# Mixer: one gate-and-value pair ahead of k and v, convolution taps one a step, half of the output projection among the last attention blocks

### What does this kernel compute?

```python
def hybrid_mixer(x, w_in, sc_conv_w, attn_sink, cc_conv_w, cc_conv_b, cc_ln_g, cc_ln_b, w_out):
    z = x @ w_in
    sc_b, sc_c, sc_h, q, k, v, cc_a, cc_gate = jnp.split(z, IN_OFFSETS, axis=-1)
    y_sc = sc_b * depthwise_conv(sc_c * sc_h, sc_conv_w)          # 3 taps
    q, k = rope(q), rope(k)                                       # 8 q heads, 2 kv heads, 64 wide
    y_att = banded_window_attention(q, k, v, attn_sink)           # blocks of 128, window 128
    u = cc_a * jax.nn.sigmoid(cc_gate)
    u = depthwise_conv(u, cc_conv_w) + cc_conv_b                  # 31 taps
    y_cc = jax.nn.silu(layer_norm(u, cc_ln_g, cc_ln_b))
    return jnp.concatenate([y_sc, y_att, y_cc], axis=-1) @ w_out  # widths 256, 512, 256

x = layer_norm(ALPHA * x + hybrid_mixer(x, ...), ln2_g, ln2_b)
```

### What does the change do?

The first of two gate-and-value pairs is done between q and k/v. Ten taps follow it at once, then one tap goes with each side step, until 60 are done. The normalisation is cut in five pieces that are put at side steps 54, 60, 63, 66 and 69. The first output half (512 of 1024 columns) of the output projection becomes the end of the side sequence, and its order of rows is short convolution, wide convolution, attention, attention. To hold its four banks, attention gets three banks instead of four for scores and transposes and one instead of two for its output. The same work is done on every engine.

```diff
 LEVELS = tuple(enumerate((2, 4, 8, 16, 32, 64)))
+OUT_ROWS = (0, 768, 256, 512)
...
+    def taps(self, n):
+
+        for _ in range(n):
+            next(self.wide, None)
+
     def beside(self, l, early=0):
 
-        wide = self.wide_conv(l)
-        done = 0
-        for n, _ in enumerate(self.conv_units(l), 1):
+        done = 10
+        for n, _ in enumerate(itertools.chain(self.conv_units(l), self.out_half(l)), 1):
             m = n + early
-            while done < min(60, (m - 17) * 4 // 3) + max(0, (m - 62) // 4):
-                next(wide, None)
-                done += 1
-            yield
-        drain(wide)
+            want = min(10 + m, 60) + sum(m >= x for x in NORM_STEPS)
+            self.taps(want - done)
+            done = max(done, want)
+            yield
 
...
+        self.ao1, self.ps3, self.norm1 = Rota([0]), Rota([4, 5, 6]), Rota([7])
+        self.first4, self.last4, self.spare4 = Rota([1, 7, 2, 3]), Rota([0, 4, 5, 6]), Rota([7, 1, 2, 3])
...
-                x = slice(k * 512 + t * 128, k * 512 + (t + 1) * 128)
-                self.wait_ge(("hi", i), ("lo", i), *ready(k))
+                d = k0s[u] // 128 + j
+                x = slice(d * 512 + t * 128, d * 512 + (t + 1) * 128)
+                self.wait_ge(("hi", i), ("lo", i), *ready(d))
...
                 self.turn_q(l, t - 2)
+        for n, _ in enumerate(self.conv_pair(l, 0), 1):
+            if n % 8 == 0:
...
-        side = self.beside(l, 1)
+        self.wide = self.wide_conv(l)
+        self.taps(10)
+        side = self.beside(l, 2)
         for n in range(6):
             next(side)
             if n % 3 == 2:
                 self.turn_k(l, n // 3)
-        mix(self.attention(l), side, 76, 74)
+        self.at(("pj", st))
+        mix(self.attention(l), side, 80, 78)
         drain(side)
-        self.project("w_out_2", l, [0, 256, 512, 768], k.xh8, k.xl8, lambda d: (("xh", l, d), ("xl", l, d)), st, ("ffn2", l))
+        keys = [("pj", st, 1, t) for t in range(4)]
+        for n, _ in enumerate(self.tiles(keys, "w_out_2", (l,), OUT_ROWS, 512, k.xh8, k.xl8, lambda d: (), self.last4, 4)):
+            if n in (9, 11):
+                self.to_hT_tile(("ffn2", l), n // 11, self.spare4)
+        self.all4.n = 0
+
+    def out_half(self, l):
+
+        k, st = self.k, ("mix", l)
+        self.mark(("hlast", ("ffn2", l)))
+        units, banks = [], []
+        for u, k0 in enumerate(OUT_ROWS):
+            units.append(self.coming("w_out_2", (l,), n_pieces(k0, 0)))
+            if u == 2:
+                continue
+            held = range(2, 4) if u == 3 else (u,)
+            order = [(t, v, j) for t in range(4) for v in held for j in range(2)]
+            for t, v, j in order if u == 3 else [(t, u, j) for j in range(2) for t in range(4)]:
+                wh, wl, i = units[v]
+                d = OUT_ROWS[v] // 128 + j
+                if v == j == 0:
+                    banks.append(self.bank(self.first4, ("pj", st, 0, t)))
+                x = slice(512 * d + 128 * t, 512 * d + 128 * t + 128)
+                self.wait_ge(("hi", i), ("lo", i), *([("xah", l, t), ("free", ("aot", l, t))] if u == 3 else [("xh", l, d), ("xl", l, d)]))
+                a = self.three(banks[t][:, :], k.xh8[:, x], k.xl8[:, x], HALF(wh, j), HALF(wl, j), v == j == 0, v == 3 and j == 1)
+                done = [("pj", st, 0, t)] if v == 3 and j else []
+                if t == 3 and j:
+                    done.append(("used", i))
+                if done:
+                    a.then_inc(*self.up(*done))
+                yield
 
     def turn_q(self, l, t):
         k = self.k
...
-                    self.spend(first + 1 if half else first)
+                    for i in (first + 1,) if half else held or (first,):
+                        self.spend(i)
                     self.ahead()
...
         self.rope_q(l, 3)
+        drain(self.conv_pair(l, 0))
+        self.wide = self.wide_conv(l)
+        self.taps(5)
         used = [self.take() for _ in range(2)]
         self.rope_k(l, 0)
+        self.taps(5)
         for i in used:
...
+        self.at(("pj", st))
+        mix(self.attention(l), side, 80, 78)
         drain(side)
-        self.project(4, st, ("ffn2", l), ALPHA, "ln2", 1e-5)
+        self.project(4, st, ("ffn2", l), ALPHA, "ln2", 1e-5, self.held)
...
+    def conv_pair(self, l, j):
+        k = self.k
         cp = k.ccp[:, :].rearrange("p (j n) -> p j n", j=2)
-        for j in range(2):
-            yield from self.steps()
-            yield from self.steps()
-            self.wait_ge(("cgs", l, j), ("ca", l, j), ("pads", l))
-            self.tt(cp[:, j, 15:527], k.bank(("ca", l, j))[:, :], z[0], ALU.mult).then_inc(
-                *self.up(("cuu", l, j), ("free", ("ca", l, j))))
-        yield from self.short_conv(l)
+        yield from self.steps()
+        yield from self.steps()
+        self.wait_ge(("cgs", l, j), ("ca", l, j), ("pads", l))
+        self.tt(cp[:, j, 15:527], k.bank(("ca", l, j))[:, :], k.t3[0][:, :], ALU.mult).then_inc(
+            *self.up(("cuu", l, j), ("free", ("ca", l, j))))
+
+    def out_half(self, l):
+
+        yield from self.steps()
+        yield from self.steps()
+        self.held = self.take(), self.take()
+        for _ in range(16):
+            yield
...
         self.wait_ge(("csd", l))
         self.e.reciprocal(z[:, 0:512], z[:, 0:512]).then_inc(*self.up())
+        yield
         for j in range(2):
             ac = HALF(k.acc, j)
             self.wait_ge()
             self.stt(ac, ac, k.col(("cc_lg", l), j), z[:, 0:512], ALU.mult, ALU.mult).then_inc(*self.up(("ccn", l, j)))
-            self.lower(HALF(k.xl8, 6 + j), ac, HALF(k.xh8, 6 + j), [("xh", l, 6 + j)], [("xl", l, 6 + j)])
+        yield
+        for j in range(2):
+            self.lower(HALF(k.xl8, 6 + j), HALF(k.acc, j), HALF(k.xh8, 6 + j), [("xh", l, 6 + j)], [("xl", l, 6 + j)])
...
-        bank = self.bank(self.ps, ("cm", l))
+        bank = self.bank(self.norm1, ("cm", l))
...
-        bank = self.bank(self.ps, ("aot", l, nb))
+        bank = self.bank(self.ps3, ("aot", l, nb))
...
-        out = self.bank(self.main2, ("ao", at))
+        out = self.bank(self.ao1, ("ao", at))
...
+        for n, _ in enumerate(self.conv_pair(l, 0), 1):
+            if n == 9:
+                self.turned_q(l, 2)
+        self.turned_q(l, 3)
         used = [self.take() for _ in range(2)]
-        self.turned_q(l, 2)
         self.value(l, 0)
         for i in used:
             self.spend(i)
             self.ahead()
-        self.turned_q(l, 3)
         self.value(l, 1)
+        self.wide = self.wide_conv(l)
+        self.taps(10)
         side = self.beside(l)
         for n in range(6):
...
```

More of the change, by code:

```diff
@@ L375 @@
 LEVELS = tuple(enumerate((2, 4, 8, 16, 32, 64)))
+OUT_ROWS = (0, 768, 256, 512)
+NORM_STEPS = (54, 60, 63, 66, 69)
 BLOCKS = tuple((nb, kvh, max(nb - 1, 0), min(nb + 2, 4) - max(nb - 1, 0)) for nb in range(4) for kvh in range(2))
@@ L498, in tail_end, with conv_units @@
         pass
+    def conv_units(self, l):
+        yield from self.conv_pair(l, 1)
+        yield from self.short_conv(l)
+    def taps(self, n):
+        for _ in range(n):
+            next(self.wide, None)
     def beside(self, l, early=0):
-        wide = self.wide_conv(l)
-        done = 0
-        for n, _ in enumerate(self.conv_units(l), 1):
+        done = 10
+        for n, _ in enumerate(itertools.chain(self.conv_units(l), self.out_half(l)), 1):
             m = n + early
-            while done < min(60, (m - 17) * 4 // 3) + max(0, (m - 62) // 4):
-                next(wide, None)
-                done += 1
+            want = min(10 + m, 60) + sum(m >= x for x in NORM_STEPS)
+            self.taps(want - done)
+            done = max(done, want)
             yield
-        drain(wide)
 ENGINES = ("pe", "dve", "act", "pool")
@@ L617, in tiles, with to_hT_tile @@
             held = []
-    def to_hT_tile(self, st, t):
+    def to_hT_tile(self, st, t, rota=None):
         k = self.k
@@ L623, in to_hT_tile @@
         for d4 in range(2):
-            bank = self.bank(self.ps, ("hT", st, t, d4))
+            bank = self.bank(rota or self.ps, ("hT", st, t, d4))
             self.turn(bank, [x[:, t * 1024 + d * 128:t * 1024 + (d + 1) * 128] for d in range(4 * d4, 4 * d4 + 4)],
@@ L1011, in mixer @@
                 self.turn_q(l, t - 2)
+        for n, _ in enumerate(self.conv_pair(l, 0), 1):
+            if n % 8 == 0:
+                self.turn_q(l, 1 + n // 8)
         units = [self.coming("w_in_2", (l,), tuple((512 * u + 128 * j, 1280, 256) for j in range(4))) for u in range(2)]
@@ L1023, in mixer @@
                 a.then_inc(*self.up(*([("used", i)] if t == 3 else []), *([("kv", l, t // 2)] if u and t % 2 else [])))
-            if t % 2:
-                self.turn_q(l, 2 + t // 2)
-        side = self.beside(l, 1)
+        self.wide = self.wide_conv(l)
+        self.taps(10)
+        side = self.beside(l, 2)
         for n in range(6):
```

(62 more changed lines are left out.)

### What does the profiler show before the change?

The page is one execution under the profiler, slowest core; times in us unless marked ns, Lnnn a source line. Parts: engine busy times, 40 slices in busy tenths (PEclk is TensorE's granted clock), DMA queues, the critical chain, the costliest instruction groups (busy, mean ns, idle before and its releaser), DMA issues. The chain is left out here.

```text
span 3586.4 us, 42414 instructions
## 1 busy us (share of the span) xinstructions
PE 3357.7 (94%) x16776; PEld 2741.2 (76%) x16776; DVE 1725.5 (48%) x2508; ACT 1104.1 (31%) x1619; POOL 146.8 (4%) x204
## 2 busy tenths in 40 slices
PE   6989889989989999999999997999999999989999
PEld 5767777867767777778888766888888887668887
DVE  6645654456644643354332685333443336753334
ACT  5432223333432222223321343332223213423321
POOL 1000000000000000000000101000000000010000
PEclk9999999999999999999999998999999999989999
DMA  5222212222221111132232211233233322123232
GB/s 219 76 78 83 71 60 71 71 92 100 77 85 62 54 47 53 48 106 95 99 107 99 77 36 65 94 100 110 79 101 100 112 89 78 34 71 100 94 112 76
DMA packets 83493, 303.11 MB, mean 85 GB/s; under 512 B 9680, under 2 KB 9952, under 8 KB 83296
## 3 DMA queue, kind: packets, MB, share of 16 engines
q1 hardware_dynamic: 78064, 283.11, 23.5%
q0 software_dynamic: 5232, 17.31, 1.4%
HBM read 295.66 MB, written 4.72 MB: 84 GB/s over the span
## 5 line engine op out<-in xcount | busy, mean ns | idle before, releaser
L553 PE MATMUL bank<-hh,whi 128*128 128x512 f32 (+1 forms) x2704 | 1083.6, 401 | 38.2 <-DVE mrg L1138 11.1
L555 PE MATMUL bank<-hh,wlo 128*128 128x512 f32 (+1 forms) x2704 | 1037.3, 384 | 0.0
L554 PE MATMUL bank<-hl,whi 128*128 128x512 f32 (+1 forms) x2704 | 1035.6, 383 | 0.0
L1138 DVE TENSOR_TENSOR wlo<-raw,whi 128x1024 fp32r<-128x1024 f32 x498 | 610.4, 1226 | 809.2 <-ACT whi L1996 744.2
L1996 ACT CAST whi<-raw 128x1024 fp32r<-128x1024 f32 x498 | 524.2, 1053 | 755.3 <-PE bank L555 696.9
L553 PEld LDWEIGHTS bank<-hh,whi 128*128 128x128 f32 x2704 | 521.6, 193 | 167.9 <-issue 47.7
L555 PEld LDWEIGHTS bank<-hh,wlo 128*128 128x128 f32 x2704 | 519.9, 192 | 98.8
L554 PEld LDWEIGHTS bank<-hl,whi 128*128 128x128 f32 x2704 | 522.1, 193 | 81.1 <-issue 2.7
L553 PE MATMUL bank<-whi,fh 128*128 128x512 f32 x704 | 274.4, 390 | 0.0
L555 PE MATMUL bank<-whi,fl 128*128 128x512 f32 x704 | 273.9, 389 | 0.0
L554 PE MATMUL bank<-wlo,fh 128*128 128x512 f32 x704 | 273.9, 389 | 0.0
(11 more groups left out here) (319 smaller groups left out, 3724.3 us busy)
## 6 DMA issues: line engine op xcount, KB each, us to landing
raw<-in_W SPq DMA_DIRECT2D x514, 512.0 KB, 3.3
bc<-in_ln_g POOLq DMA_DIRECT2D x6, 512.0 KB, 4.0
bc<-in_ln_b POOLq DMA_DIRECT2D x6, 512.0 KB, 5.6
xn<-in_x SPq DMA_DIRECT2D x4, 512.0 KB, 9.4
mrg<-in_W SPq DMA_DIRECT2D x2, 1024.0 KB, 13.0
AR<-in_W SPq DMA_DIRECT2D x2, 1024.0 KB, 17.6
xn<-in_x POOLq DMA_DIRECT2D x4, 512.0 KB, 5.3
xd<-xn POOLq DMA_DIRECT2D x4, 512.0 KB, 3.5
```

Of the source, the lines that this page charges most:

```text
L553: e.matmul(out, ah, bh, start=first, stop=False, skip_group_check=True)
L554: e.matmul(out, ah, bl, start=False, stop=False, skip_group_check=True)
L555: return e.matmul(out, al, bh, start=False, stop=last, skip_group_check=True)
L1138: return self.e.tensor_tensor(o, a, b, op)
```

### How fast was the old version?

| | us |
|---|---|
| time, median of three runs | 3585.95 |
| lowest and highest | 3582.99, 3592.53 |
| profiled execution, its time | 3588.47 |
| profiled execution, its span | 3586.4 |
| TensorE (PE) matmuls busy | 3357.7 (94%) |
| VectorE (DVE) busy | 1725.5 (48%) |
| ScalarE (ACT) busy | 1104.1 (31%) |
| mean granted TensorE clock | 0.973 |

### Did it help?

Change in run time: -0.26%.

| | before | after |
|---|---|---|
| median us (10 runs each) | 3585.34 | 3578.03 |
| lowest, highest | 3578.18, 3592.53 | 3566.62, 3581.30 |
| ratio after/before, 95% interval | | 0.9974 (0.9962 to 0.9987) |
| profiled execution, its time / span | 3588.47 / 3586.4 | 3571.56 / 3569.5 |
| TensorE busy | 3357.7 | 3355.1 |

The change made the kernel faster by 0.26%, some 7 us, where 30 us were forecast. The two mixers, measured between the same two instructions, are 5.1 and 4.9 us shorter, 10.0 us together. The profiled executions differ by 16.9 us; the other 6.9 us lie outside the mixers, in code that is the same in both kernels.

A forecast was written before the change was run, and what follows sets the result against it. TensorE was taken to bound the kernel. Each layer wins about 15 us of idle and 6 us of clock loss, less about 6 us of costs: net 15, 30 in all, from 3586 to 3556 us, range 3532 to 3578.

The forecast's parts named there:

- independent work of 21.6 us: End of the attention stage: 96 output projection matmuls, 0.225 us each at full clock, against the 12.28 us wait and its neighbours.
- about 15 of 23.4 us of idle time: Attention and side products, each layer: about 15 us of TensorE's 23.4 us idle expected to go.
- of 17 us of clock loss about 6: Attention stage, each layer: granted clock 0.89 of 154 us loses 17 us; a denser TensorE wins back about 6.
- against that stand about 6 us: Costs a layer: three banks behind VectorE, ten taps (7.5 us) among rope steps, and the ring of four refilling at the end.
- one PSUM bank fewer as one term of three: Attention's scores and transposes turn over three banks, not four, behind VectorE; part of about 6 us of costs a layer.
- its way to a slower kernel: Attention banks: 64 uses a layer each wait 0.38 us more, adding 24 us; 3596 us; slower by over 0.3%: chance 0.06.

### Why the forecast of 30 us came out at 7

**The main cause.** The change took away TensorE's largest wait, 12.28 us in each mixer, but the time that TensorE works at 1.2 GHz, half of full rate, did not shrink with it: the waits left behind still switched the clock down, and now work stood where idle time had been. Before the change a mixer had 37.5 us at half clock, and the longest such stretch lay over the hole: TensorE worked in 6.95 of its 17.1 us. After it four waits of 3.06, 2.60, 3.56 and 4.66 us were left in the attention stage, with 34.1 us at half clock over and behind them, and in the last stretch TensorE worked 19.21 of 20.5 us. With matmuls whose results nobody reads put into the four waits, and nothing else changed, the clock stayed at 1.00, a mixer took 227.8 us instead of 239.9, and the kernel 0.9906 of the time before instead of 0.9974. That is 24 us for both mixers. It is by chance about what the forecast was short of: it is all of the clock loss, of which the forecast wanted only a part back.

The Trainium skill, TensorE: Matmul & The Clock Gate, section "Why this matters for your kernels", says that idle gaps of TensorE between bursts of matmuls bring its clock back down. The trace agrees: with the waits in place the mixer's mean granted clock was 0.93, with them filled 1.00.

**Right: the hole could be filled.** The forecast said that independent work of 21.6 us would take the place of the largest wait. That wait, for a copy that ScalarE does behind the Silu and casts of the normalisation, went from 12.28 to 4.66 us. The forecast expected about 15 of 23.4 us of idle time in the attention stage to go, and subtracted 6 us of new costs. Over the whole mixer idle time fell by 7.5 us, from 27.0 to 19.5 us. Not all of that is the hole: 3.3 us come from the handover to the next feed-forward part, where a wait of 3.52 us for the first normalised tile shrank to 0.2 us. The forecast hadn't seen that one.

**The step that failed: "of 17 us of clock loss about 6" would go, since a denser TensorE should fall to the lower clock less.** The time at half clock went from 37.5 to 34.1 us a mixer, hardly at all, and less of it was idle, so TensorE was busy 2.4 us longer with the same 1107 instructions: a loss of 2.4 instead of a gain of 6 us, 8.4 of the 9.9 us missing in each mixer. Density on average wasn't what mattered. The single waits were: with the last one filled alone, the mixer took 231.6 us. The 17 us were too many as well. They were reckoned as 0.11 of the whole 154 us of the attention stage, beside 23.4 us of idle time, but some 12 of the 34 us at half clock in that stage were idle themselves (10.2 us in the stretch over the hole) and so counted twice. By the run with the waits filled, the same work takes an estimated 206.4 us of TensorE at full rate, so the clock cost about 11.6 us in the whole mixer before (218.03 us busy) and 14.1 us after (220.45 us busy).

**Also mis-sized: "against that stand about 6 us", with one PSUM bank fewer as one term of three.** The new bank assignment (three banks instead of four for scores and transposes, one instead of two for attention's output), put into the kernel before by itself, made each mixer 10.1 us longer (255.1 against 245.0 us) and the kernel slower by 0.49%. A fourth bank for scores and transposes, given to the kernel after for as long as one is free, made the mixers 11.0 and 6.4 us shorter (228.9 and 233.2 us). The forecast had named this as its way to a slower kernel, through half a tap at each of 64 uses of a bank. It came not as 64 equal delays: by itself it made waits of 3.38, 3.54 and 14.29 us before transposes, in the places of 2.79, 1.11 and 12.28 us, and several of 1.3 to 1.6 us. Of the 10.1 us 8.7 were idle time and only 1.4 came through the clock. In the kernel after the clock had more of it: 7.6 of the 11.0 us in the first mixer, 2.3 of 6.4 in the second. The two causes overlap: the lost bank makes two of the four waits, and the waits bring the stretches at half clock, so their numbers must not be added.

The Trainium skill, Perfetto Trace Analysis, section "Optimization Strategy", reads a gap that repeats on the engine that should be saturated as a possible lack of SBUF or PSUM for the next tile. The trace agrees: the three waits before transposes (3.06, 2.60 and 3.56 us) ended when VectorE freed a bank, and with a fourth bank one of 3.50 us was left.

**The rest of the waits.** The 4.66 us wait isn't a matter of banks: with the fourth bank it stayed. TensorE needed a copy of 0.48 us from ScalarE, which had a table load, two Silu and two casts of the normalisation ahead of it, 3.96 us by its own rows (1.28 + 2 x 0.72 + 2 x 0.62). With the normalisation left out the mixer took 218.1 us, 21.8 us less, though VectorE and ScalarE had only 7 us less work each and TensorE about 4 us.

**What stays open.** Why the clock stays down for about 20 us after one wait and 7 us after an equal one wasn't settled. The kernel after with a fourth bank showed both, in its two mixers, at a difference of 4.3 us. Nor did the length of a wait settle whether the clock fell: before the change a wait of 1.63 us had 6.8 us at half clock behind it, and with the fourth bank one of 2.23 us had none. It wasn't tried either to fill all waits of the kernel before, which would show what its own clock loss is worth, or how much of the gain of 5 us a mixer belongs to the pair ahead of k and v and how much to the moved half of the projection.

### What carries over to other kernels?

When idle time of TensorE is to be filled, look at the granted clock of the very stretch, and at the waits just ahead of it: work moved into a hole whose clock is down runs at half rate. Count short waits as more than their length: the half-clock stretches that went with four waits of 2.60 to 4.66 us cost 12.1 us a mixer here, and a wait of 1.63 us had one too. Which waits have one is read from the granted clock and not from their length. Unread matmuls put into them are a quick way to measure the cost. Count the clock loss only where TensorE works, since what lies over idle time is already counted as idle. And price PSUM banks that are given up with a run of that alone: here they cost 10.1 us a mixer, twice what the change gained.

### What did the runs show of the hardware that wasn't expected?

- More work made the kernel faster: with 75 more matmuls a layer, whose results nobody reads, put into TensorE's waits, the two mixers took 24 us less, and the mean granted clock rose from 0.93 to 1.00.
- The clock stayed down long after the wait was over, while TensorE was fully at work: 20.5 us with 19.21 us busy, from 1.3 us before the end of 4.66 us of idleness.
- The long idle stretch had no longer time at half clock than a short one: 17.1 us over 12.28 us of idleness, 20.5 us with 4.66 us of it, and 6.8 us behind 1.63 us. Filling the long one before the change won nothing (244.9 against 245.0 us), filling the short one after it 8.3 us.
